# The stages in front of the experts rewritten in a hybrid diffusion layer: S5 directions in the partitions, the projection beside the S5 products, small inputs as tiles, the bias of down in the rounds

### Which function is being tuned?

```
mod = silu(cond) @ w_ada + b_ada            # 6 rows of 1024 for each of 2 streams: shift, scale, gate, twice
h = rms_norm(x) * (1 + scale1) + shift1
proj = h @ w_in                             # 768 columns to the S5 mixer, 256 to the Fourier mixer
# S5: 48 groups of 16 channels, a 64-dim complex diagonal state each, forward and backward over the tokens
s_t = A s_{t-1} + B u_t ;  y = d * u + Re(C s)  (both directions) ;  z = gelu(y) ; z * sigmoid(z @ w_glu)
# Fourier: real part of a 2-D DFT over (positions, 64 channels), then a 64x64 map for each of 4 groups
x = x + gate1 * (concat(S5, Fourier) @ w_out)
h2 = rms_norm(x) * (1 + scale2) + shift2
# 32 experts, top 4 of each token: softmax weights, clamped SwiGLU
x = x + gate2 * sum_e comb_e * (act(h2 @ w_gate_e + b_gate_e, h2 @ w_up_e + b_up_e) @ w_down_e + b_down_e)
y = rms_norm(x) * norm_f_g
```

### Which lines change?

Only the stages in front of the experts, the placing of ring slots and one bias are touched; the expert loads, the products of gate, up and down and the tail are as they were.

- The host lays inputs out as tiles: parameters, B, C, tokens with positions, rows of the biases, `w_ada` and `w_in` in 16 KB rows, GLU and output weights with channels in a new order, the four Fourier blocks inside the constants. Many small loads become a few, and the transposes of the parameters go.
- S5: the two directions lie in the two halves of the partitions, so one set of instructions serves both. `gm`, `ca` and the kernels are made once for 48 groups; the element count per instruction doubles and their number halves. The first part of `gm` (real) is made before the norm, the second after it, `ca` after that.
- PE: table transposes stand between the halves of the projection; the kernel products move behind the local products, and the T products and `mod_chunk(3)` to `(5)` in front of the products with states. ACT copies each state of the scan into `SC` for these; T goes out and comes back on ACT's queue.
- One transpose stage instead of two behind gelu. Gate, shift and scale rows of the second half go to HBM and come back as a tile `rb`, so that PE spreads only the first two rows; norm and modulation run for each 128 tokens apart.
- The down bias becomes a third part of `bias3` and four products a round; accumulators are cleared by a memset instead.
- The ring's second expert has its slots in another order (`HOME`); the S5 split of the biases runs on DVE instead of POOL and ACT. `SCRATCH` 2048 becomes 1024.

The core of the diff:

```diff
+        HOME = ((0, 1, 2, 3, 4, 5), (7, 9, 10, 6, 8, 11))
+        gm = at("gm", A_OFF, [P, 2, G, CH, HS])
+        ca = at("ca", D_OFF, [P, 2, 5, G, HS])
...
+        STAGES = (("m12", 1), ("gs1", 2), ("sh1", 2), ("gt0", 6), ("hT", 4), ("u0", 2), ("gt1", 6), ("u1", 2), ("U", 3),
+                  ("loc", 12), ("uf", 1), ("Z", 2), ("K", 4), ("yf", 1), ("y", 3), ("fin", 1), ("zT", 3), ("glu", 3),
+                  ("o", 4), ("h2T", (5, 6, 5, 6)), ("lg", (4,)), ("rk", (5,)), ("cu", (6,)), ("tb", (7,)))
# SP
+            load(PT[:, :], params_d, "params_in")
+            load(cst[:, :], cst_d, "cst_in")
+            load(Bt[:, :, :, :].rearrange("p r g h -> p (r g h)"), b_d, "b_in")
+            early(("ada", 0, 0))
...
+            load(x_tok[:, :, :].rearrange("p t d -> p (t d)"), x_d, "x_in")
+            load(pos[:, :, :].rearrange("p t d -> p (t d)"), pos_d, "pos_in")
+            early(("ada", 0, 1))
+            early(("ada", 1, 0))
+            early(("ada", 1, 1))
+            early(("w_in", 0, 0))
+            early(("w_in", 0, 1))
...
+            early(("ada", 2, 0))
+            early(("ada", 2, 1))
+            early(("ada", 3, 0))
+            sp.wait_ge(bank_full, first["K"] + 4)
+            load(wglu[:, :, :].rearrange("p k c -> p (k c)"), w_glu, "wglu_in")
+            sp.wait_ge(sem("kd_out"), 16 * 6)
+            sp.wait_ge(bank_full, first["yf"] + 1)
+            load(braw[:, :, :].rearrange("p n d -> p (n d)"), biases, "braw_in")
+            early(("ada", 3, 1))
+            early(("ada", 4, 0))
+            early(("ada", 4, 1))
+            early(("ada", 5, 0))
+            early(("ada", 5, 1))
+            for i in (1, 2, 0):
+                sp.wait_ge(early_used[i], seen[i])
+                prefetch(0, i)
...
+            sp.wait_ge(bank_full, first["y"] + 3)
+            load(wout[:, :, :].rearrange("p k c -> p (k c)"), w_out, "wout_in")
...
+            sp.wait_ge(bank_full, first["lg"] + 1)
+            prefetch(1, 5)
# PE
+            project(0)
+            gt_tables(1)
+            project(1)
...
+            for i in range(4):
+                b = claim(pe, "K", i)
+                for n in range(6):
+                    for g2 in range(2):
+                        g = 2 * (6 * i + n) + g2
+                        for r in range(2):
+                            ins = pe.matmul(b[64 * g2:64 * g2 + 48, n * 80:(n + 1) * 80],
+                                            bb[:, r, g, :, :].rearrange("p x h -> p (x h)"), ca[:, r, :, g, :],
+                                            start=(r == 0), stop=(r == 1))
+                full(ins)
...
+            mod_chunk(2)
+            pe.wait_ge(sem("T_in"), 16 * 8)
+            for kb in range(3):
+                ...
+                        pe.matmul(b[rows, kk * 64:(kk + 1) * 64], U[rows, k, :], T[rows, k, :],
+                                  start=(kk == 0), stop=False, skip_group_check=True)
+            for j in range(3, 6):
+                mod_chunk(j)
+            pe.wait_ge(sem("states_laid"), 2 * NC)
+            for kb in range(3):
+                ...
+                            ins = pe.matmul(b[64 * g2:64 * g2 + 64, kk * 64:(kk + 1) * 64],
+                                            SC[:, r, g, :, :].rearrange("p s c -> p (s c)"), ca[:, r, 1:5, g, :],
+                                            start=False, stop=(r == 1), skip_group_check=True)
# ACT
+            lay_states(range(0, 8))
+            act.wait_ge(sem("skip_added"), 2)
+            for g2 in range(2):
+                windows_out(g2, 2, slice(0, HS), slice(3 * HS, 4 * HS))
...
+            lay_states(range(8, 14))
+            act.wait_ge(sem("kd_out"), 16 * 6)
+            for g2 in range(2):
+                for jj in range(CH):
+                    r0 = 64 * g2 + 16 * jj
+                    act.dma_start(T[r0:r0 + 16, :, :], win[g2, :, :, (3 - jj) * HS:(7 - jj) * HS]).then_inc(sem("T_in"), 16)
+            lay_states(range(14, NC))
# in a round, PE and DVE
                 scatter(R - 1)
+                for dq in range(4):
+                    ins = pe.matmul(pY[32 * dq:32 * dq + 32, :], selb[:, :], bias3[:, 2, dq * QU:(dq + 1) * QU],
+                                    start=True, stop=False, skip_group_check=True)
+                ins.then_inc(sem("selb_free"), 1)
...
-                bias_row(e1)
                 dve.wait_ge(sem("glin_ready"), R + 1)
                 dve.wait_ge(sem("sgm_ready"), R + 1)
                 dve.tensor_tensor(acts[:, :], upc[:, :], sgm[:, :], ALU.mult).then_inc(sem("act_ready"), 1)
+                dve.wait_ge(sem("selb_free"), R + 1)
+                bias_row(e1)
```

More of the change, by code:

```diff
@@ L88, in constant_tile @@
     put("eye", np.tile(np.eye(NE), (4, 1)))
+    wf = np.zeros((P, 2, P), np.float32)
+    for g in range(4):
+        o = 64 * (g % 2)
+        wf[o:o + 64, g // 2, o:o + 64] = w_fnet[0, g]
+    put("wfbd", wf.reshape(P, 2 * P))
     return t
@@ L363, in _, with early @@
-            for j in range(CH):
-                rows, tau = tok_rows(j, 1)
-                load(h_tok[rows, tau, :], pos_d.rearrange("(c j) d -> j c d", j=CH)[j], "pos_in")
+            def early(unit):
+                h, turn = early_home[unit], early_turn[unit]
+                if turn:
+                    sp.wait_ge(early_used[h], turn)
+                kind, j, b = unit
+                src = w_ada[j, b] if kind == "ada" else w_in[b]
+                sp.dma_start(early_tile(unit)[:, :, :].rearrange("p k c -> p (k c)"), src).then_inc(early_in[h], 16)
@@ L423, in _ @@
+            load(brt[:, :], b_router, "route_in")
+            sp.wait_ge(sem("bias_ready"), 1)
+            sp.wait_ge(bank_full, first["zT"] + 3)
+            prefetch(0, 4)
+            prefetch(0, 5)
+            sp.wait_ge(sem("yc_ready"), 3)
+            prefetch(0, 3)
+            prefetch(1, 0)
             sp.wait_ge(bank_full, first["o"] + 4)
-            for i in range(2):
+            for i in (1, 2):
                 prefetch(1, i)
-            sp.wait_ge(bank_full, first["sh2"] + 4)
@@ L591, in gt_tables @@
                 for i in range(6):
-                    b = claim(pe, f"gt{d}", i)
+                    b = claim(pe, f"gt{r}", i)
                     for n in range(4):
-                        ins = tr(b[:, n * P:(n + 1) * P], g[:, :, 4 * i + n])
+                        k = 4 * i + n
+                        ins = tr(b[:, n * P:(n + 1) * P], gm[:, r, 2 * k:2 * k + 2, :, :].rearrange("p g j h -> p (g j h)"))
                     full(ins)
-            def spread(stage, rows):
-                for q in range(4):
-                    b = claim(pe, stage, q)
-                    full(pe.matmul(b[:, 0:MODW], C("ssel", slice(32 * q, 32 * q + 32)), rows[32 * q:32 * q + 32, :],
-                                   start=True, stop=True))
@@ L604, in _, with spread @@
-            mod_chunk(0)
-            gt_tables(0)
-            mod_chunk(1)
-            gt_tables(1)
-            pe.wait_ge(sem("wf_in"), 16 * 4)
+            def spread():
+                banks = [(claim(pe, stage, i), stage, i, j) for stage, j in (("gs1", 1), ("sh1", 0)) for i in range(2)]
+                for half in range(2):
+                    for b, stage, i, j in banks:
+                        q = 2 * half + i
+                        rows = slice(32 * q, 32 * q + 32)
+                        ins = pe.matmul(b[:, half * MODW:(half + 1) * MODW], C("ssel", rows),
+                                        mod[rows, j * MODW:(j + 1) * MODW], start=True, stop=True)
+                        if half == 1:
+                            full(ins)
+                    if half == 0:
+                        ins.then_inc(sem("spread_half"), 1)
+                        pe.wait_ge(sem("spread_half"), 1)
```

1086 lines of the change are left out of this document (460 added, 626 removed), and 3 rows, old and new, of the table STAGES.

### What did one profiled run look like?

One profiled execution on the slowest core, in us unless ns is written; L12 is line 12 of the kernel. 1 busy time (PEld: TensorE's weight loads), 2 busy tenths in 40 slices (PEclk: granted clock), 3 DMA queues, 4 the chain that ended last, 5 costly groups with the idle time before them and its releaser, 6 DMA issues.

```text
span 1246.4 us, 32961 instructions
## 1 busy us (share of the span) xinstructions
PE 968.4 (78%) x14204; PEld 589.3 (47%) x14205; DVE 365.8 (29%) x910; ACT 198.1 (16%) x347; POOL 32.6 (3%) x21
## 2 busy tenths in 40 slices
PE   1619758995799997789978687999986799877774
PEld 1416637844455554445535353555543355444432
DVE  6993594214222221112212121222221122111213
ACT  1201301111011121111111111112110111111111
POOL 4000103000000000000000000000000000000000
PEclk9958889995699999989999998999997899899996
DMA  7910597629399999999999999999999999999996
GB/s 143 411 54 1 140 370 306 259 85 396 124 424 428 426 426 426 426 427 426 425 427 425 426 427 426 427 427 427 425 426 427 425 426 427 426 426 427 425 426 207
DMA packets 55648, 449.58 MB, mean 361 GB/s; under 512 B 11662, under 2 KB 12294, under 8 KB 22502
## 3 DMA queue, kind: packets, MB, share of 16 engines
q1 hardware_dynamic: 55302, 448.63, 87.7%
q10 hardware_dynamic: 320, 0.57, 0.1%
HBM read 446.69 MB, written 2.50 MB: 360 GB/s over the span
## 4 chain that ended last, share of the span: by engine, by line
PE 46%; DMA 33%; DVE 13%; SPq 4%; issue 3%; ACT 1%; DVEq 0%; POOL 0%; ACTq 0%; PEldq 0%
DMA ring<-in_w_down 30%; PE ps L877 18%; PE ps L903 10%; SPq L455 4%; DMA ring<-in_w_ada 3%; PE ps L540 2%; PE ps L834 2%; PE ps L785 2%; PE ps L734 2%; PE ps L657 2%; PE ps L772 1%; DVE gm L1095 1%; DVE actT L1485 1%; DVE upc L1475 1%; DVE ca L1095 1%
## 5 line engine op out<-in xcount | busy, mean ns | idle before, releaser
L877 PE MATMUL ps<-ring,XT 128*32 128x256 f32 x6528 | 402.8, 399 | 69.1 <-DMA ring<-in_w_gate 36.7
L877 PEld LDWEIGHTS ps<-ring,XT 128*32 128x32 f32 x6528 | 215.8, 114 | 222.2 <-DMA ring<-in_w_gate 44.1
L903 PE MATMUL ps<-ring,actT 128*32 128x256 f32 x3264 | 195.4, 389 | 36.6 <-DMA ring<-in_w_down 33.9
L903 PEld LDWEIGHTS ps<-ring,actT 128*32 128x32 f32 x3264 | 101.8, 111 | 115.8 <-DMA ring<-in_w_down 37.4
L1473 DVE TENSOR_SCALAR gcl<-ps 128x256 f32<-128x256 f32 x51 | 21.7, 425 | 274.1 <-PE ps L877 274.1
L1475 DVE TENSOR_SCALAR upc<-ps 128x256 f32<-128x256 f32 x51 | 21.6, 425 | 252.2 <-PE ps L877 252.2
L1068 ACT COPY selT<-ps 128x256 f32<-128x256 f32 x51 | 19.0, 372 | 331.6 <-PE ps L540 331.6
L1065 ACT ACT_TABLE_LOAD x51 | 65.4, 1283 | 0.9
L853 PE MATMUL ps<-ys,selT 32*128 32x256 f32 x832 | 62.8, 418 | 0.5 <-ACT ys L1070 0.5
L834 PE MATMUL ps<-h,sel 128*32 128x256 f32 x832 | 57.9, 398 | 4.0 <-DVE sel L1441 4.0
L1065 ACT ACTIVATE sgm<-gcl 128x256 f32<-128x256 f32 x51 | 21.3, 417 | 215.6 <-DVE gcl L1473 215.6
(11 more groups left out here) (258 smaller groups left out, 806.2 us busy)
## 6 DMA issues: line engine op xcount, KB each, us to landing
ring<-in_w_gate SPq DMA_DIRECT2D x64, 2048.0 KB, 29.8
ring<-in_w_up SPq DMA_DIRECT2D x64, 2048.0 KB, 35.3
ring<-in_w_down SPq DMA_DIRECT2D x64, 2048.0 KB, 39.0
ring<-in_w_ada SPq DMA_DIRECT2D x12, 2048.0 KB, 12.4
ring<-in_w_in SPq DMA_DIRECT2D x2, 2048.0 KB, 12.6
wout<-in_w_out SPq DMA_DIRECT2D x1, 4096.0 KB, 13.5
wglu<-in_s_w_glu SPq DMA_DIRECT2D x1, 2304.0 KB, 10.8
x_between<-x_tok SPq DMA_DIRECT2D x1, 1024.0 KB
```

The lines of the kernel that those rows point to most:

```text
L877: ins = pe.matmul(out[32 * fq:32 * fq + 32, :], XT[:, k % 2, (k // 2) * 32:(k // 2) * 32 + 32], w(i)[:, k % 4, fq * QU:(fq + 1) * QU], sta ...
L903: ins = pe.matmul(pY[32 * dq:32 * dq + 32, :], actT[:, k % 2, (k // 2) * 32:(k // 2) * 32 + 32], w(i)[:, k % 4, dq * QU:(dq + 1) * QU], st ...
```

### How long did it take before?

| | us |
|---|---|
| median of 3 runs (lowest to highest) | 1242.0 (1241.17 to 1242.47) |
| profiled execution | 1248.21 |
| its span, first to last instruction | 1246.4 |
| PE busy | 968.4 (78% of the span) |
| DVE busy | 365.8 (29%) |
| ACT busy | 198.1 (16%) |
| bytes moved by DMA | 449.58 MB, 360 GB/s read over the span |

### Faster or slower?

The edit saved 5.1% of the run time.

The changed kernel takes 1180.5 us (median; 1179.6 to 1183.7), the kernel before 1242.2 us in the same comparison: a ratio of 0.9485, 95% interval [0.9462, 0.9509], 5.2% faster. The prediction was 1178 us with a range of 1153 to 1204. The profiled execution takes 1180.7 us with a span of 1178.8.

What follows compares the result with a forecast made beforehand. Bound: the expert stage's saturated transfer, so end = first refill + 892 + 19 us. Front terms -52 +2 +22 -17 -2 +0 +0 -9 -8 move the refill from 335.4 to 271: 1242 - 64 = 1178 us, range 1153 to 1204.

Steps and rivals of the forecast that it cites:

- To the projection: Front up to the projection's start: at 54 us instead of 105.97, 52 us earlier, ends 50 and 58.
- To the kernel products: Front from projection start to kernel products: local products done at 98 us, 96 kernel products in 10 us, done at 120.
- T: Windows go out and come back on ACT's queue between state copies, landing in 4.6 us: T in at 143.5.
- rival 2: T's eight loads come behind SP's biases and two units, everything from T on 13 us later: 1191 us; chance 0.20.
- The adaLN stream is late: Ahead of the state products: adaLN loads wait for ring slots behind T, last chunk at 171, stage 73 us instead of 51.
- rival 1: Ahead of the state products: adaLN stream not late, they start about 150, 21 us earlier: 1157 us; chance 0.18.
- State products: S5's y products with the states: 96 instead of 240, taking 11.4 us instead of 28.5, done at 182.4.
- Biases, GLU, output projection: After gelu: GLU and output projection keep 45.0 us together; DVE's bias split of 21 us is hidden beside them.
- Norm and router: Norm, modulation and router behind the output projection: 17 us instead of 25.8, bounds 13 to 20.
- Rounds: Expert stage: four added bias products fit into PE's wait, 0 to 0.3 us a round; effect 0, ends 0 and +2.
- Rival 4: Expert rounds dearer, 1.5 us each, refills behind long runs come late by some 10 us: 1188 us; chance 0.05.
- Rival 3: Front: PE stays at its lower clock; all of it puts the refill at 386, time 1293 us; chance 0.02.

Runs made afterwards that it cites:

- the run with the later memset: Changed kernel with GpSimd's memset of 4608 elements put behind VectorE's first three products: 1181.6 us.
- the bias experiments: Changed kernel with the four down-bias products of each round left out: 1181.4 us; with them done four times over (16 products): 1181.5 us.
- the run with the short rows alone: Changed kernel with T's loads on SP's queue, last window stores before state copies, GLU's weights and biases behind adaLN units, output weights before expert units: 1158.9 us.

### Why was the prediction right, step by step?

The law held: first refill + 892.3 + 19.3, against 892 and 19. What was left was the instant of the first refill, 271 predicted and 267.2 measured. The steps to it:

| | predicted | changed kernel |
|---|---|---|
| projection starts | 54 | 55.1 |
| local products done, scan starts | 98 | 93.3 |
| kernel products done | 120 | 108.7 |
| T in | 143.5 | 147.0 |
| last adaLN chunk done | 171 | 174.2 |
| state products done | 182.4 | 180.7 |
| GLU starts | 187.4 | 184.6 |
| output projection done | 232.4 | 229.7 |
| logits copied | 249.4 | 244.9 |
| first refill | 271 | 267.2 |

*To the projection:* right, term by term. VectorE was through at 33.4 (said 31), the last half chunk at 37.0 (said 35); the data set the start, as the run with the later memset confirms, and the order of VectorE is where most of it comes from.

*To the kernel products:* 11 us too late in the sum. I kept the 13.5 us of the local products of before; they took 9. In the kernel before they pause for up to 3.1 us between turns, here for 0.4 to 0.9; why I didn't test. F-net's projection took 7.2 us, not 8.7, and the 96 kernel products 7.2 us, below the lower bound of 8 that I drew from the nearest row: a row of other shape bounds less than it seems to.

*T:* the step that failed in its mechanism while its time came out. The sum had 23.5 us from the kernels to T; it took 38. The stores' issue took 6.8 us for 2.7, a state copy 0.52 us for 0.35, the eight issues 14 for 5, the landing 11.4 for 4.6. So it is rival 2 that came, which had 0.20: T came in behind the biases and the two units that SP loads at that moment, 14.5 us later than the sum had it behind the kernels where the rival said 13. It also named the limit, that SP runs out of free slots. The runs show both: held back, T lands in 5.5 us; with the limit removed, in 26.4. The rival's total of 1191 did not come, because the kernels stood ready 11 us sooner and the stages behind T were shorter. What an earlier T gives depends on what pays for it: nothing where the adaLN stream is held back for it (1180.2), 10 us where it goes ahead of the stream in SP's own queue and is in 15 us sooner (1170.4).

*The adaLN stream is late:* right. From T to the last chunk it took 27.3 us where the sum had 27.5. T's error cost so little because the earlier kernels (11 us) and the longer way to T (14.5 us) nearly cancel ahead of it: 174.2 for 171. Against rival 1, which gave 150 for the state products without this wait: ACT's copies would have held them until 162.2 in this kernel.

*State products:* 6.3 us for 11.4. Of the two bounds, 3.2 and 11.4, I took the row of the same stage; the middle would have been nearer.

*Biases, GLU, output projection:* right (45.0 us as in the earlier trace rows). The split of the biases is hidden, in 13.9 us for 21: its four casts take 1.75 us where I gave 3.46. The Trainium skill (VectorE: DVE Perf Modes, Mode 2×_2P — use both read ports for one tensor) lets an operation with one tensor input use both read ports, two elements a cycle, which one with two inputs cannot; the subtractions in between took 3.35 us for the same 3072 columns, so the trace agrees.

*Norm and router:* 15.2 us for 17, within the bounds of 13 and 20; routing 22.4 for 21.5, which had none.

*Rounds:* right, with the bias experiments: no cost at 4, none at 16. Rival 4 falls. Rival 3 (PE at its lower clock throughout the front) falls with the granted clock of 0.83 there and with GLU and the output projection at their old lengths.

So the total was right to 2.5 us of the median largely by luck. In the front terms of +11, -14.5, +5 and +2 cancelled to a first refill 3.8 us sooner than predicted. The way from profile to median then went the other way: the profiled execution of before lay 6.2 us above the median that I subtracted from, that of the changed kernel (1180.66) lies on its median (1180.5), so the 68.2 us between the first refills are 61.7 us between the medians. The sum took this shift for the same in both kernels, without a reason. What was not luck is the frame: one instant counts, and the data stream, not the engine, is what comes late in the middle.

### What carries over to other kernels?

Where the rest of a kernel is one saturated transfer, find the instant at which it starts and spend all effort on what stands ahead of it. Loads of short rows that the path waits for belong ahead of the bulk in the bulk's own queue, not beside it in another: here that gave 10 us, and with the stores that precede them, larger state copies and an order of transfers and products by need 27 us in all. A wait that looks like the cause may be what keeps a rival transfer in check, so before it is removed, ask which queue it lets loose.

### What did the runs show of the hardware that I had not expected?

- A DMA issue can hold its engine for long when the other queue is loaded: 0.49 us with SP held back, 5.8 us beside two units, two issues in 26.5 us while SP's units ran through. The first three of the eight still took 0.3 to 0.5 us beside the two units. ACT's copies behind a held issue wait as long.
- Short rows keep the DMA engines busy while they move little, so a busy share of 1.0 is no sign of full rate. T's eight loads by themselves, with SP held back, moved 72 GB/s at a share of 0.91:

```profile
126.00:137.00 11.00, 0.03 (x2) 0.03 (x2) 9.45 (x23) 9.28 (x19) 0.00 (x0) 0.50 0.91 72
```

In the changed kernel the share stays near 1.0 from 124 to 147 us. From 130 to 140 us, while the units run, 386 GB/s move; from 140 us on, when the last unit runs out (it lands at 142.4) and T's rows are left, 122:

```profile
124.00:130.00 6.00, 0.00 (x0) 0.00 (x0) 5.55 (x14) 5.64 (x12) 0.00 (x0) 0.50 0.96 240
130.00:140.00 10.00, 0.00 (x0) 0.00 (x0) 8.00 (x20) 1.32 (x3) 0.00 (x0) 0.50 0.99 386
140.00:147.00 7.00, 0.05 (x2) 0.06 (x2) 0.00 (x0) 4.12 (x9) 0.00 (x0) 0.50 1.01 122
```

Long rows alone, behind the short ones in the run with the short rows alone, moved 428 GB/s at 1.01:

```profile
126.00:152.00 26.00, 17.21 (x256) 10.43 (x256) 14.12 (x34) 24.52 (x46) 0.00 (x0) 0.78 1.01 428
```

- A VectorE operation of 48 columns took 3.63 us while GpSimd cleared a tile (until 6.51 us), and 0.19 us without it. The Trainium skill (SBUF — State Buffer, SBUF: two separate sides) has the two engines share a pair of ports, and whichever starts first, GpSimd or a VectorE operation that needs the pair, locks it for its whole instruction; the run agrees, for the memset starts at 2.57 us and the operation ends at 6.55.
- A copy of four states of 192 columns takes 1.54 us, four copies of one 2.08: less of a copy is fixed price than I thought.
